# The first tokens of two expert stages: picked by TensorE from rows in SBUF instead of gathered from HBM

**Profile.** How to read it: one execution, slowest core, us unless ns; L and a number is a source line. 1 busy time by engine, 2 the same in 40 slices (tenths; PEclk the granted TensorE clock), 3 DMA queues, 4 the chain that set the end, 5 groups by cost and what they waited for, 6 DMA issues and landing times. The chain is left out here.

```text
span 3280.0 us, 56917 instructions
## 1 busy us (share of the span) xinstructions
PE 2774.2 (85%) x25137; PEld 1772.0 (54%) x25137; DVE 1076.3 (33%) x1774; ACT 617.7 (19%) x1146; POOL 182.1 (6%) x186
## 2 busy tenths in 40 slices
PE   7998677887788999997599999996997887877785
PEld 2545366776523444443297789884444645544443
DVE  4333466777452111343511011103216652110113
ACT  0001255555212000002201000101003621000001
POOL 0210011111100000000100000000000001000000
PEclk8998688899979999998699999997997997999997
DMA  8633222222211454650299999614101028999995
GB/s 323 206 103 109 73 56 57 57 58 58 106 71 52 125 153 125 221 218 15 94 281 345 363 340 320 227 71 144 52 26 71 1 83 345 427 426 427 426 427 207
DMA packets 245578, 597.70 MB, mean 182 GB/s; under 512 B 24732, under 2 KB 135870, under 8 KB 230104
## 3 DMA queue, kind: packets, MB, share of 16 engines
q1 hardware_dynamic: 213880, 488.79, 40.7%
q0 software_dynamic: 17824, 51.97, 5.2%
q10 hardware_dynamic: 13632, 53.32, 4.1%
HBM read 547.19 MB, written 46.83 MB: 181 GB/s over the span
## 5 line engine op out<-in xcount | busy, mean ns | idle before, releaser
L2894 PE MATMUL ps<-hier_wb,hier_xt 128*64 128x256 f32 x2048 | 245.3, 396 | 76.1 <-DMA hier_wb<-in_expert_w_up 40.9
L1951 PE MATMUL ps<-ffn_h,ffn_wb 128*128 128x512 f32 x704 | 304.2, 595 | 5.9 <-ACT ffn_h L1632 5.9
L3293 PE MATMUL ps<-moe_xt,moe_wb 128*128 128x152 f32 (+2 forms) x2112 | 303.6, 307 | 5.2 <-DMA moe_wb<-in_moe_w 3.5
L3293 PEld LDWEIGHTS ps<-moe_xt,moe_wb 128*128 128x128 f32 x2112 | 291.8, 192 | 18.2 <-DMA moe_wb<-in_moe_w 4.0
L2894 PEld LDWEIGHTS ps<-hier_wb,hier_xt 128*64 128x64 f32 x2048 | 162.9, 143 | 169.8 <-issue 67.9
L1951 PEld LDWEIGHTS ps<-ffn_h,ffn_wb 128*128 128x128 f32 x704 | 134.4, 191 | 175.7 <-issue 174.4
L2030 PE MATMUL ps<-ffn_g,ffn_wd 128*128 128x512 f32 x352 | 155.2, 603 | 2.6 <-PEq L1906 2.6
L2910 PE MATMUL ps<-hier_wb,hier_actT 128*64 128x512 f32 x512 | 116.9, 598 | 17.3 <-DMA hier_wb<-in_expert_w_down 10.6
L3719 PE MATMUL ps<-in_u,in_wb 128*128 128x512 f32 x256 | 113.5, 606 | 5.9 <-ACT in_u L3744 5.9
L2030 PEld LDWEIGHTS ps<-ffn_g,ffn_wd 128*128 128x128 f32 x352 | 67.8, 193 | 89.2 <-issue 89.2
L3300 PE MATMUL ps<-moe_hT,moe_wb 128*128 128x152 f32 (+1 forms) x880 | 112.8, 290 | 0.0
(11 more groups left out here) (565 smaller groups left out, 3984.1 us busy)
## 6 DMA issues: line engine op xcount, KB each, us to landing
moe_wb<-in_moe_w SPq DMA_DIRECT2D x54, 2048.0 KB, 12.6
hier_wb<-in_expert_w_gate SPq DMA_DIRECT2D x32, 2048.0 KB, 37.0
hier_wb<-in_expert_w_up SPq DMA_DIRECT2D x32, 2048.0 KB, 38.1
hier_wb<-in_expert_w_down SPq DMA_DIRECT2D x32, 2048.0 KB, 38.4
moe_wb<-in_moe_w SPq DMA_DIRECT2D x27, 1536.0 KB, 9.1
ada_late<-in_ada_w ACTq DMA_DIRECT2D x8, 3072.0 KB, 11.8
ffn_wb<-in_ffn_w SPq DMA_DIRECT2D x22, 1024.0 KB, 8.5
ada_rest<-in_ada_w POOLq DMA_DIRECT2D x64, 256.0 KB, 3.3
```

Source lines behind the costliest of these rows:

```text
L1951: mm = pe.matmul(k.ps[:, bank + q, :], wb[:, j, q, c, o * P:(o + 1) * P], h[:, c, :], start=c == 0, stop=c == KC - 1)
L2894: mm = pe.matmul(k.ps[both_halves(a), bank, 0:256], xs[:, c, :], wb[:, slot, at:at + 256], start=c == 0, stop=c == KC - 1)
L3293: mm = pe.matmul(k.ps[:, bank, 0:width], wb[:, slot, at:at + P], xs[:, c, 0:width], start=c == 0, stop=c == KC - 1)
```

**Old kernel.**

| what | value |
|---|---|
| time, median of 3 runs | 3267.01 us (3265.32 to 3274.23) |
| the profiled execution | 3281.93 us, span 3280.0 us |
| TensorE (PE) busy | 2774.2 us, 85% of the span |
| VectorE (DVE), ScalarE (ACT), GpSimd (POOL) busy | 33%, 19%, 6% |
| DMA, mean over the span | 182 GB/s, 597.70 MB |
| largest matmul groups | L2894 245.3 us, L1951 304.2 us, L3293 303.6 us |

**Reference program.**

```python
def moe_swiglu(h, router_w, router_b, w1, w3, w2):          # first block, 8 experts
    logits = (h @ router_w).astype(jnp.float32) + router_b.astype(jnp.float32)
    top_logit, top_idx = lax.top_k(logits, TOP_K)
    top_p = jax.nn.softmax(top_logit, axis=-1)
    gates = jnp.einsum('btk,btke->bte', top_p,
                       jax.nn.one_hot(top_idx, N_EXPERTS, dtype=jnp.float32)).astype(h.dtype)
    y = jnp.zeros_like(h)
    for e in range(N_EXPERTS):
        y = y + gates[..., e:e + 1] * swiglu(h, w1[e], w3[e], w2[e])
    return y

def _hier_moe(h, wg, bg, we, be, w_gate, w_up, w_down):     # second block, 32 experts
    ...
    expert = g_sel[:, None] * MOE_EXPERTS_PER_GROUP + top_i
    ...
    order = jnp.argsort(e_flat)
    e_s, tok_s, w_s = e_flat[order], tok_flat[order], w_flat[order]
    ...
    def expert_block(args):
        xblk, eid = args
        return (jax.nn.silu(xblk @ w_gate[eid]) * (xblk @ w_up[eid])) @ w_down[eid]
    ...
    return jnp.zeros((T, D), h.dtype).at[tok_s].add(y_s)
```

**Change tried.** The routing keeps all four row tiles in SBUF (`early.rows`, four buffers instead of two) and still stores them to HBM. After the masks are made, TensorE multiplies the row tiles by the masks (`choose`), which puts the first slots' inputs into PSUM already turned; ScalarE copies them to `xt` (`take`), in two rounds in the second stage and three in the first. The first gather, its turn and its copy go. The token numbers of slots picked this way are no longer computed. The wait for the stored rows moves out of the routing, to GpSimd ahead of its first gather that remains, and to ScalarE ahead of the first reuse of the rows' buffers. In the first stage the residual's eight scalings on ScalarE move from the start of the expert block in between the first expert's steps.

```diff
+class FirstTokens:
+
+    def __init__(self, k, stack, name, xt, rounds, tables, listed):
+        self.rows = k.sb(f"{name}_row", [P, NT, D], stack=stack)
...
+    def choose(self, pe, n, holds):
+        lo, hi = self.rounds[n]
+        for c in range(lo, hi):
+            for q in range(NT):
+                if self.tables == 1:
+                    out, which = self.columns(n, c), holds[:, 0, q, :]
+                else:
+                    out, which = self.columns(n, c).rearrange("p (a n) -> p a n", a=self.tables), holds[:, :, q, :]
+                mm = pe.matmul(out, self.rows[:, q, c * P:(c + 1) * P], which, start=q == 0, stop=q == NT - 1)
+        mm.then_inc(self.chosen, 1)
+
+    def take(self, act):
+        width = self.xt.shape[2]
+        for n, (lo, hi) in enumerate(self.rounds):
+            act.wait_ge(self.chosen, n + 1)
+            act.activation(self.xt[:, lo:hi, :],
+                           self.k.ps[:, self.bank(n), 0:(hi - lo) * width].rearrange("p (c n) -> p c n", n=width), ACT.Copy)
+
+    def wait_stored(self, engine):
+        for signal, count in self.rows_stored:
+            engine.wait_ge(signal, count)
...
 def route(...):  # TensorE
-                for a in range(2):
+                for a in early.listed:
                     for q in range(NT):
                         mm = pe.matmul(k.ps[0:R, 0, 256 + a:257 + a], holds[:, a, q, :], token[:, q:q + 1],
                                        start=q == 0, stop=q == NT - 1)
-                mm.then_inc(k.prod_v.sem, 1)
+                    mm.then_inc(k.prod_v.sem, 1)
+                pe.wait_ge(k.a_for_v.sem, k.a_for_v.at(NT))
+                early.choose(pe, 0, holds)
...
+                for n in range(1, len(early.rounds)):
+                    if n == len(early.rounds) - 1:
+                        pe.wait_ge(k.v_for_t.sem, k.v_for_t.at(5))
+                        pe.matmul(k.ps[0:1, 2, 256:256 + OVER + 1], k.square("ones")[0:E, 0:1], ind[:, :], start=True,
+                                  stop=True).then_inc(k.prod_v.sem, 1)
+                    early.choose(pe, n, holds)
 # ScalarE
-                    if q >= 2:
-                        act.wait_ge(k.stored[q % 2].sem, k.stored[q % 2].at(16))
...
-                for j in range(2):
-                    act.wait_ge(k.stored[j].sem, k.stored[j].at(32))
+                early.take(act)
 # GpSimd
-            @block.gpsimd
-            def _(pool):
-                for j in range(2):
-                    pool.wait_ge(k.stored[j].sem, k.stored[j].at(32))
-                pool.wait_ge(k.v_for_p.sem, k.v_for_p.at(2))
+        early.rows_stored = [(k.stored[j].sem, k.stored[j].at(32)) for j in range(2)]
...
 def stage_hier(k, h, rms):
+            xt = [sb("xt0", [P, KC, P], stack=blocks)]
+            early = FirstTokens(k, blocks, "hier", xt[0][:, :, :], [(0, 4), (4, 8)], 1, (1,))
+            xg = early.rows[:, 0:2, :]
...
-                    gather_pair(pool, 0)
+                    early.wait_stored(pool)
                     gather_pair(pool, 1)
                     list_tokens(k, r, pool)
...
-                    turn_pair(0)
-                    turn_pair(1)
                     hidden(0)
...
-                        if e >= 2 and e % 2 == 0 and e // 2 + 1 < PAIRS:
+                        if e % 2 == 0 and e // 2 + 1 < PAIRS:
                             turn_pair(e // 2 + 1)
...
 def stage_first_moe(k):
+            early = FirstTokens(k, blocks, "moe", xt[:, 0, :, :], ROUNDS, 2, ())
+            xg, yb = early.rows[:, 0:2, :], early.rows[:, 2:4, :]
...
-                    gather_block(pool, 0)
                     list_tokens(k, r, pool)
+                    early.wait_stored(pool)
...
-                    for n in range(3):
-                        x_rounds(0, n)
                     for b in range(E):
-                        pe.wait_ge(xt_ready, X_ROUNDS[b + 1])
+                        if b:
+                            pe.wait_ge(xt_ready, X_ROUNDS[b + 1])
                         (small_block if SMALL[b] else big_block)(b)
...
+                            if b == 0 and f < KC:
+                                norm.residual(act, f)
...
-                    norm.residual(act)
                     for b in range(E):
+                        if b == 1:
+                            early.wait_stored(act)
                         (small_block if SMALL[b] else big_block)(b)
```

More of the change, by code:

```diff
@@ L1633, in modulated, with residual @@
                            bias=self.out[:, 1, c:c + 1]).then_inc(k.h_made.sem, 1)
-    def residual(self, act):
+    def residual(self, act, only=None):
         k = self.k
-        for c in range(KC):
+        for c in range(KC) if only is None else (only,):
             act.wait_ge(k.scaled.sem, k.scaled.at(c + 1))
@@ L2201, in __init__, with bank, columns @@
         self.narrower = ()
+class FirstTokens:
+    def __init__(self, k, stack, name, xt, rounds, tables, listed):
+        self.rows = k.sb(f"{name}_row", [P, NT, D], stack=stack)
+        self.xt, self.rounds, self.tables, self.listed = xt, rounds, tables, listed
+        self.chosen = own_signal(k, stack, f"{name}_chosen")
+        self.k, self.rows_stored = k, []
+    def bank(self, n):
+        return 4 + n
+    def columns(self, n, c):
+        width = self.xt.shape[2]
+        at = (c - self.rounds[n][0]) * width
+        return self.k.ps[:, self.bank(n), at:at + width]
+    def choose(self, pe, n, holds):
[9 more added lines that the diff above has]
+    def take(self, act):
+        width = self.xt.shape[2]
+        for n, (lo, hi) in enumerate(self.rounds):
[5 more added lines that the diff above has]
+            engine.wait_ge(signal, count)
 class RankedRouting(Routing):
@@ L2257, in overflow_pairs, with route @@
             engine.nop()
-def route(k, r, h, norm=None, prefetch=None):
+def route(k, r, h, early, norm=None, prefetch=None):
     nc, t = k.nc, k.t
@@ L2268, in route @@
     R = r.token_rows[0]
-    tables = 2 if grouped else 1
+    tables, tokens = 2 if grouped else 1, len(early.listed)
     wr, bias, iota = k.router_w[r.name], k.router_bias[:, r.bias_at:r.bias_at + NLOG], k.iota
@@ L2278, in route @@
     with ExitStack() as s:
-        row = sb("row", [P, 2, D], stack=s)
+        row = early.rows
         place, place_b = sb("place", [P, NT, 4], stack=s), sb("place_b", [P, NT, 4], stack=s)
@@ L2376, in _ @@
                           stop=True).then_inc(k.prod_v.sem, 1)
-                pe.wait_ge(k.v_for_t.sem, k.v_for_t.at(5))
-                pe.matmul(k.ps[0:1, 2, 256:256 + OVER + 1], k.square("ones")[0:E, 0:1], ind[:, :], start=True,
-                          stop=True).then_inc(k.prod_v.sem, 1)
+                for n in range(1, len(early.rounds)):
[4 more added lines that the diff above has]
+                    early.choose(pe, n, holds)
             @block.scalar
@@ L2388, in _ @@
                     act.wait_ge(k.prod_a.sem, k.prod_a.at(q + 1))
-                    if q >= 2:
-                        act.wait_ge(k.stored[q % 2].sem, k.stored[q % 2].at(16))
                     taken = k.ps[:, 4 + q % 2 * 2:6 + q % 2 * 2, :]
                     if r.rows_by_part:
-                        act.activation(row[:, q % 2, :].rearrange("p (c r) -> p r c", c=KC),
+                        act.activation(row[:, q, :].rearrange("p (c r) -> p r c", c=KC),
                                        taken.rearrange("p a (r c) -> p (a r) c", c=KC), ACT.Copy)
                     else:
-                        act.activation(row[:, q % 2, :].rearrange("p (a b) -> p a b", a=2), taken, ACT.Copy)
+                        act.activation(row[:, q, :].rearrange("p (a b) -> p a b", a=2), taken, ACT.Copy)
                     act.drain().then_inc(k.a_for_v.sem, 1)
-                    act.dma_start(rows_d[q * P:(q + 1) * P, :], row[:, q % 2, :]).then_inc(k.stored[q % 2].sem, 16)
+                    act.dma_start(rows_d[q * P:(q + 1) * P, :], row[:, q, :]).then_inc(k.stored[q % 2].sem, 16)
                 act.wait_ge(k.v_for_a.sem, k.v_for_a.at(1))
@@ L2550, in _ @@
                                   ALU.add)
[L2551 to L2554, removed]
+                for a in early.listed:
+                    dve.wait_ge(k.prod_v.sem, k.prod_v.at(4))
+                    dve.tensor_copy(slot_token[:, a:a + 1], k.ps[0:R, 0, 256 + a:257 + a])
+                dve.wait_ge(k.prod_v.sem, k.prod_v.at(4 + tokens))
                 if ranked:
@@ L2591, in _ @@
                 dve.tensor_tensor(w1, w0, e1[:, :], ALU.mult)
-                dve.wait_ge(k.prod_v.sem, k.prod_v.at(6))
+                dve.wait_ge(k.prod_v.sem, k.prod_v.at(5 + tokens))
                 dve.tensor_copy(over_count[:, :], k.ps[0:1, 2, 256 + OVER:256 + OVER + 1])
                 dve.tensor_scalar(over_expert[:, :], k.ps[0:1, 2, 256:256 + OVER], float(E - 1), None, ALU.min)
-            @block.gpsimd
-            def _(pool):
-                for j in range(2):
```

(63 more changed lines are left out.)

**Estimate beforehand.** TensorE's idling for the gather bounded both stage starts, the weight stream the second stage's end. Gains of 9 us (first stage) and 10.5 us (second) sum to 19.5 us, giving 3247.5 us, range 3236 to 3258.

**Outcome.** New time over old: 0.9941, so faster.

The changed kernel took 3255.66 us, median of 11 runs (3239.6 to 3264.19), beside 3273.83 us for the kernel before, also of 11 runs (3265.32 to 3280.24). The ratio is 0.9941, with a 95% interval of 0.9927 to 0.9955: 14.7 to 23.9 us less. The profiled execution has a span of 3262.4 us beside 3280.0.

A forecast was written before the change was run, and what follows sets the result against it.

The forecast's parts named there:

- How much earlier the first products come: Start of both expert stages: without store, gather and turn, first products come 14 us earlier in the first, 13 in the second.
- the forecast 11.5 us: First stage, before the first expert: 64 picking instructions, 8.8 us at the high clock, taken as 11.5 for granted clock 0.5.
- the price of 0.22 us: Second stage, token picking: 3.57/16 = 0.22 us per instruction at the low clock, 14 us at worst.
- the forecast 10: Second stage, token picking: the 64 instructions take nearer 10 us than 14 as the clock rises.
- The second stage, forecast 10.5 us: Weight stream's 14 us gap at 78 GB/s closes, worth 11.4 us, less 1 us for a late restart: 10.5.
- The first stage, forecast 9 us: DMA engines already 0.94 busy, so some of the 14 us returns as waiting for weights; 9 us reaches the end.
- the narrow blocks: First stage: where some of the 14 us was to return as TensorE waiting for weights; no separate size.
- the later request for the weight pieces: First stage, after the longer routing: later weight pieces issued some 5 us later, part of the return.
- The route to slower: Weights set both stages, clock stays low: first ends 5 us later, second gains nothing, row traffic adds 5; 3277 us, chance 0.04.

**Why the prediction was right, and which step was not.**

The main cause of the measured outcome, 0.9941 of the time before (0.9927 to 0.9955), is the weight stream: TensorE's earlier start counts only by as much as it lets the weights come sooner. In the second stage that holds to the end, with the DMA engines 1.01 busy at 427 GB/s over 370 us in which TensorE is busy 293 us. In the first stage, as changed, it holds up to the fifth of eight experts, where TensorE waits for weights the last time; behind it TensorE's own work sets the length. From the second stage's router to its last expert it took 524.3 us on average in four kernels with this stage as changed (their first stages differ), and 534.8 us in the two kernels with the old second stage: 10.5 us. The first stage, from its router to its overflow blocks, gained 4.9 us, 505.1 us in three kernels with this stage as changed and 510.0 us in the two with the old one. Together that is 15.4 us, inside the interval of the total. Each stage length is from one execution of a kernel; kernels with the same stage differ by up to 3 us.

- **How much earlier the first products come.** Forecast were 14 us in the first stage and 13 us in the second; measured were 15.2 and 14.0 us. Picking the tokens in the first stage took the forecast 11.5 us: 0.22 us per instruction in the first round, 0.14 us afterwards, at a granted clock of 0.84 over the 12 us around it. In the second stage the price of 0.22 us had been read from instructions with one column where the new ones have 128; these took 0.18 and 0.12 us in the two rounds, and from the first to the end of the last 10.7 us, near the forecast 10.
- **The second stage, forecast 10.5 us, measured 10.5 us.** Before the change its ring of eight pieces was full and the DMA engines were 0.27 busy for 15 us, until TensorE freed the first piece. Now the refill, SyncE's request for a ninth piece, comes 14.6 us earlier and the hole is 0.93 busy, at 326 GB/s; behind it both kernels move 427 GB/s. With TensorE's early start kept and only the refill held back, to 53.5 us after the router instead of 41 to 43, the stage took 531.5 us, 5.3 to 8.3 us more than in those four kernels, although TensorE's first product, at 39.4 us, was as early as in two of them. That the sum meets the mean to 0.1 us is luck: by single pairs of profiles the stage gained 7.6 to 12.6 us. The Trainium skill's page "DMA: Bandwidth & Descriptors" (Specifications) gives a fabric ceiling of 435 GB/s, and an HBM limit of about 358 GB/s per core as half of a stack's 716. This trace, with one core at work, shows 427 GB/s over 370 us, under the first and above the second, and the measurement decides.
- **The first stage, forecast 9 us, measured 4.9 us: the step that missed.** The prediction let some of the 14 us return as waits for weights and sized that return at 5 us; it was about 10. Between the profiles before and after, the first product moved by 15.2 us and the stage's end by 5.6 us, so 9.6 us returned. Of these, 6.6 us are waits for weights (3.5 us before the change, 10.1 us after it) and 0.6 us other gaps. The last 2.4 us the prediction had no term for: TensorE was busy 455.6 us instead of 453.2 with the same 3664 instructions, as the granted clock falls behind a wait. In the 49 us that hold the longest wait and what follows, the clock was 0.93, partly at the lower level of 1.2 GHz; before the change it was 1.00 there, all of it at 2.4 GHz.
- **Why the return was so large.** The DMA engines were already 0.93 to 1.03 busy from the first request for weights on, so there was almost no hole to close. TensorE's last wait for weights ended 256.8 to 258.2 us after the router in all five kernels whose first stage picks its tokens on TensorE, whether the first product came at 31 or at 40 us; 247 to 248 us of TensorE's own work followed in each. In the profile before, that wait ended at 264.2 us. From 19 us after the router, where the first weights are asked for in both kernels, to 155 us after it, the four windows of 12, 20, 49 and 55 us add up to 42.8 MB before (at 334, 198, 305 and 361 GB/s) and 44.6 MB after (334, 214, 332 and 365): 1.9 MB, by an estimate 5.1 us at 365 GB/s, about the size of what was kept.
- **Where the prediction sought the return.** It named the narrow blocks and the later request for the weight pieces behind the routing, which came 6.1 us later. Two waits of 2.00 us do come behind narrow blocks, but the largest single wait, 6.11 us, lies earlier, in the first expert. Asking for all six pieces during the routing removed this wait but held the routing block open, so that the first product came 8.9 us later; the stage took 505.8 us, the same. Starting the token list only once TensorE had finished two gate products removed it as well, with the first product where it was; the stage took 506.6 us, with 10.0 us of waits in the second and later blocks. So the late request does not set the stage's end, nor does the moment at which the list is written. What the list's writes cost the stage in all is not shown, as no kernel ran without them.
- **The route to slower.** It needed the weights to set both stages, which in the first they do for half its length, and the clock to stay low while the tokens are picked, which it did not: the granted clock was 0.84 over the 12 us from 19 us after the first router.

The forecast drop was 19.5 us and the measured medians differ by 18.2 us. The time forecast, 3247.5 us, was counted from a median of three runs, 3267.01 us, where eleven gave 3273.83; that alone is 6.8 of the 8.2 us by which 3255.66 us lies above it. The match of the drop is partly luck: the two stages account for 15.4 us, and the stretch between them, with the same code, varied by 12 us from profile to profile. Two totals do not follow their stages. With the first stage alone changed the kernel was 8 to 23 us faster, where its stage gained 2.7 to 5.5 us, and with the refill alone held back it was no slower than the change. What of the total beyond 15.4 us belongs to the change stays open, and so do these two.

**What to carry to other kernels.**

When a wait of the computing engine is taken away in a stage that streams weights, ask what the stream was doing during that wait: if the ring was full and the DMA engines idle, the time is won to the end; if they were busy, most of it comes back, as a wait for weights and as a lower clock behind the wait. A single large wait on a late transfer is not yet the limit: two ways of removing it here left the stage's end within 1 us. And where untouched code varies by as much as the effect, measure stages from a fixed point in each, and over several kernels that share the stage.

**What the runs showed of the hardware that was not expected.**

Small writes hold up a large stream far beyond their bytes. Beside the eight scatters of 4-byte token numbers the DMA engines were 1.02 busy but moved 214 GB/s, against 332 and 365 GB/s in the next two stretches. The slow stretch moved with the scatters. They began 31.7, 37.8 and 40.6 us after the router in three kernels, and from 31 us on the stream moved 214, 272 and 331 GB/s for 20 us, then 332, 285 and 270 GB/s for 49 us. In the second stage, beside another eight, it still moved 326 GB/s; why it lost less there is not shown. The Trainium skill's page "DMA: Bandwidth & Descriptors" (Specifications) gives 512 B as the smallest transfer that reaches line rate, with a read-modify-write below; the scatters' writes are far below it, and no run here shows the read-modify-write.

Issuing a DMA is not always cheap. Of SyncE's issues of weight pieces of 1.5 and 2 MB the shortest took 0.4 us, but with six sent one after the other the median was 4.2 us and the longest 5.2 us, and this ended the routing block late. With the change itself, where four pieces are sent one after the other behind the routing, one issue took 12.6 us.
